# HGRN2 decay stage: whole score levels per insertion point, value products ahead of state products, output squares on VectorE

## The diff under test

Levels 0 to 3 go whole: level 0 ahead of step 2 and level 1 ahead of step 6 of slot 4, level 2 ahead of step 4 and level 3 ahead of step 7 of slot 5. Levels 0, 1 and 2 take only the first 64, 96 and 112 keys of a chunk, and the masked copies the same rows. In the outputs all 16 value products come first, with the start flag on the first chunk of each PSUM bank alone, and then the 7 state products, which accumulate. The squares of the outputs move from ScalarE to a VectorE multiplication directly behind the addition.

```diff
@@ -667,37 +667,35 @@
                     sp.wait_ge(slot_split, 5)
                     load_key_slot(sp, l)
 
+            def level_rows(L):
+                return P - (64 >> L) if L < 3 else P
+
             def pool_part(pool):
                 nc.gpsimd.memset(XP[:, 0:3], 0.0).then_inc(st_zero, 1)
                 nc.gpsimd.memset(SC[:, :, :, :], 0.0).then_inc(sc_zero, 1)
                 nc.gpsimd.memset(ST[:, :, :], 0.0).then_inc(st_zero, 1)
 
             def pe_part(pe):
-                def level(L, chunk):
-
-                    if chunk == 0:
-                        pe.wait_ge(ql_ready, 2 * (L + 1))
-                        if L >= 2:
-                            pe.wait_ge(sc_ready, 2 * (L - 1))
-                    for j in range(2):
-                        rows = slice(64 * j, 64 * j + 64)
-                        last = nc.tensor.matmul(ps[:, 4 + 2 * (L % 2) + j, chunk * 64:(chunk + 1) * 64],
-                                                KL[L % 2][rows, chunk * P:(chunk + 1) * P],
-                                                QL[L % 2][rows, chunk, :], start=True, stop=True)
-                    if chunk == NCH - 1:
-                        last.then_inc(level_done, 1)
+                def level(L):
+                    keys = level_rows(L)
+                    pe.wait_ge(ql_ready, 2 * (L + 1))
+                    if L >= 2:
+                        pe.wait_ge(sc_ready, 2 * (L - 1))
+                    for c in range(NCH):
+                        for j in range(2):
+                            rows = slice(64 * j, 64 * j + 64)
+                            last = nc.tensor.matmul(ps[0:keys, 4 + 2 * (L % 2) + j, c * 64:(c + 1) * 64],
+                                                    KL[L % 2][rows, c * P:c * P + keys],
+                                                    QL[L % 2][rows, c, :], start=True, stop=True)
+                    last.then_inc(level_done, 1)
 
                 def levels_0_1(k):
-                    for chunk in (2 * (k % 4), 2 * (k % 4) + 1):
-                        level(k // 4, chunk)
+                    if k in (2, 6):
+                        level(k // 4)
 
                 def levels_2_3(k):
-                    if 2 <= k < 6:
-                        for chunk in (2 * (k - 2), 2 * (k - 2) + 1):
-                            level(2, chunk)
-                    if k >= 6:
-                        for chunk in range(4 * (k - 6), 4 * (k - 6) + 4):
-                            level(3, chunk)
+                    if k in (4, 7):
+                        level(2 + k // 7)
 
                 pe.wait_ge(bank_free[1], 1)
                 project_slot(pe, 3, 3, 1, ahead=3)
@@ -714,8 +712,7 @@
                                             TI[:, half * HALF:(half + 1) * HALF], start=True, stop=True)
                 last.then_inc(diag_done, 1)
 
-                for c in range(NCH):
-                    level(4, c)
+                level(4)
 
                 pe.wait_ge(gate_loaded, 64)
                 pe.wait_ge(conv_step, 4)
@@ -727,16 +724,14 @@
 
                 def middle(k):
                     if k == 2:
-                        for c in range(NCH):
-                            level(5, c)
+                        level(5)
                         pe.wait_ge(gates_read, 1)
                         for half in range(2):
                             last = nc.tensor.matmul(ps[:, 2 + half, :], WA[:, :],
                                                     XC[:, half * HALF:(half + 1) * HALF], start=True, stop=True)
                         last.then_inc(rec_gate_done, 1)
                     if k == 4:
-                        for c in range(NCH):
-                            level(6, c)
+                        level(6)
                         pe.wait_ge(gates_read, 2)
                         for c in range(NCH):
                             last = nc.tensor.transpose(ps[:, 2 + c // 4, (c % 4) * P:(c % 4 + 1) * P],
@@ -763,18 +758,18 @@
 
                 def outputs(k):
                     if k == 2:
-                        pe.wait_ge(qe_ready, 1)
                         for c in range(NCH):
-                            if c >= 1:
-                                pe.wait_ge(st_ready, 2 * c)
-                                nc.tensor.matmul(ps[:, 6 + c // 4, (c % 4) * P:(c % 4 + 1) * P], ST[:, c - 1, :],
-                                                 bT[:, c * P:(c + 1) * P],
-                                                 start=True, stop=False, skip_group_check=True)
                             for j in range(2):
                                 rows = slice(64 * j, 64 * j + 64)
-                                last = nc.tensor.matmul(ps[rows, 6 + c // 4, (c % 4) * P:(c % 4 + 1) * P],
-                                                        VTOK[:, c, rows], SC[:, c, j, :],
-                                                        start=(c == 0), stop=True, skip_group_check=True)
+                                nc.tensor.matmul(ps[rows, 6 + c // 4, (c % 4) * P:(c % 4 + 1) * P],
+                                                 VTOK[:, c, rows], SC[:, c, j, :],
+                                                 start=(c % 4 == 0), stop=(c == 0), skip_group_check=True)
+                        pe.wait_ge(qe_ready, 1)
+                        for c in range(1, NCH):
+                            pe.wait_ge(st_ready, 2 * c)
+                            last = nc.tensor.matmul(ps[:, 6 + c // 4, (c % 4) * P:(c % 4 + 1) * P], ST[:, c - 1, :],
+                                                    bT[:, c * P:(c + 1) * P],
+                                                    start=False, stop=True, skip_group_check=True)
                         last.then_inc(o_done, 1)
                     if k == 5:
                         pe.wait_ge(osq_ready, 1)
@@ -870,9 +865,6 @@
                 act.wait_ge(root_ready, 1)
                 nc.scalar.activation(TH[:, :], TH[:, :], ACT.Sqrt).then_inc(root_ready, 1)
                 exp_and_ln()
-                act.wait_ge(o_ready, 1)
-                act.wait_ge(diag_done, 1)
-                nc.scalar.activation(bQ[:, :], bCUM[:, :], ACT.Square).then_inc(osq_ready, 1)
                 slot_hi(8)
                 act.wait_ge(oms_done, 1)
                 nc.scalar.activation(wide(bF[:, :]), pair(2), ACT.Ln, scale=1.0 / HD, bias=eps[:, 0:1])\
@@ -926,11 +918,12 @@
                         dve.wait_ge(sc_zero, 1)
                     else:
                         dve.wait_ge(sc_ready, 2 * L)
-                    m = LM[:, L * 64:(L + 1) * 64].rearrange("p (o b n) -> p o b n", o=1, n=n)
+                    keys = level_rows(L)
+                    m = LM[0:keys, L * 64:(L + 1) * 64].rearrange("p (o b n) -> p o b n", o=1, n=n)
                     for j in range(2):
-                        to = SC[:, :, j, :].rearrange("p c (b s n) -> p c b s n", s=2, n=n)[:, :, :, 1, :]
-                        of = ps[:, 4 + 2 * (L % 2) + j, :].rearrange("p (c b n) -> p c b n", c=NCH, n=n)
-                        nc.vector.copy_predicated(to, m.broadcast_to([P, NCH, 64 // n, n]), of)\
+                        to = SC[0:keys, :, j, :].rearrange("p c (b s n) -> p c b s n", s=2, n=n)[:, :, :, 1, :]
+                        of = ps[0:keys, 4 + 2 * (L % 2) + j, :].rearrange("p (c b n) -> p c b n", c=NCH, n=n)
+                        nc.vector.copy_predicated(to, m.broadcast_to([keys, NCH, 64 // n, n]), of)\
                             .then_inc(sc_ready, 1)
 
                 read(0, bF[:, :])
@@ -1042,6 +1035,9 @@
                 dve.wait_ge(od_ready, 1)
                 dve.wait_ge(o_done, 1)
                 nc.vector.tensor_tensor(wide(bCUM[:, :]), pair(3), wide(OD[:, :]), ALU.add).then_inc(o_ready, 1)
+                dve.wait_ge(o_ready, 1)
+                dve.wait_ge(diag_done, 1)
+                nc.vector.tensor_tensor(bQ[:, :], bCUM[:, :], bCUM[:, :], ALU.mult).then_inc(osq_ready, 1)
 
                 dve.wait_ge(root_ready, 2)
                 nc.vector.tensor_tensor(TI[:, :], TI[:, :], TH[:, :], ALU.mult).then_inc(rooted, 1)
```

## What the kernel has to compute

```python
SEQ, D_MODEL, DEPTH = 1024, 1024, 2
HG_HEADS = 4; HG_DK = 64; HG_DV = 64; HG_CHUNK = 64

def step(state, inp):                     # chunked_gated_recurrence, one chunk
    qc, kc, vc, gc = inp
    cum = jnp.cumsum(gc, axis=2)
    diff = cum[:, :, :, None, :] - cum[:, :, None, :, :]
    decay = jnp.where(incl, jnp.exp(jnp.where(incl, diff, 0.0)), 0.0)
    scores = jnp.einsum('bhtd,bhsd,bhtsd->bhts', qc, kc, decay)
    o = (jnp.einsum('bhts,bhse->bhte', scores, vc)
         + jnp.einsum('bhtd,bhde->bhte', qc * jnp.exp(cum), state))
    last = cum[:, :, -1, :]
    state = (jnp.exp(last)[..., None] * state
             + jnp.einsum('bhsd,bhse->bhde', kc * jnp.exp(last[:, :, None, :] - cum), vc))
    return state, o
...
o = rmsnorm(o, norm_g.reshape(HG_HEADS, HG_DV)).reshape(b, s, HG_HEADS * HG_DV)
return (o * jax.nn.silu(g.astype(jnp.float32))).astype(q.dtype)
```

## Baseline

| | before |
|---|---|
| time, median of 3 runs | 2530.76 us (2529.58 to 2531.31) |
| profiled execution | 2528.23 us, span 2526.3 us |
| busy PE / PEld / DVE / ACT / POOL | 98% / 78% / 65% / 37% / 38% |
| granted TensorE clock, mean | 0.995 |
| chain that ended last | PE 92%, DVE 5%, ACT 2%, issue 1% |
| of it the level products (L684) | 2.4% |
| of it the projections and other split products (L242) | 42% |

### Its profile

One profiled execution on the slowest core, in us unless ns is written; L12 is line 12 of the kernel. 1 busy time (PEld: TensorE's weight loads), 2 busy tenths in 40 slices (PEclk: granted clock), 3 DMA queues, 4 the chain that ended last, 5 costly groups with the idle time before them and its releaser, 6 DMA issues.

```text
span 2526.3 us, 32060 instructions
## 1 busy us (share of the span) xinstructions
PE 2486.2 (98%) x12772; PEld 1977.2 (78%) x12772; DVE 1635.4 (65%) x1773; ACT 925.6 (37%) x1342; POOL 955.2 (38%) x531
## 2 busy tenths in 40 slices
PE   8999999999999999999999999999999999999998
PEld 6777776777888888888877777667878888888887
DVE  6887358558766666655677863865696666665554
ACT  6354136635333333100244341565353333321003
POOL 2000420426655555433520014022475555545333
PEclk9999999999999999999999999999999999999998
DMA  5111110042222222522220111002322222234221
GB/s 184 34 43 18 50 30 2 1 150 75 93 92 78 81 92 75 200 100 100 100 68 9 52 34 38 18 1 93 100 75 92 84 76 92 78 127 153 100 101 67
DMA packets 208293, 193.22 MB, mean 76 GB/s; under 512 B 31249, under 2 KB 180881, under 8 KB 208146
## 3 DMA queue, kind: packets, MB, share of 16 engines
q1 hardware_dynamic: 208146, 191.17, 23.2%
HBM read 147.11 MB, written 44.04 MB: 76 GB/s over the span
## 4 chain that ended last, share of the span: by engine, by line
PE 92%; DVE 5%; ACT 2%; issue 1%; POOL 0%; SPq 0%; DMA 0%; DVEq 0%; ACTq 0%
PE ps L242 42%; PE ps L2053 31%; PE ps L1469 3%; PE ps L1446 3%; PE ps L684 2%; PE ps L1458 2%; PE ps L1917 2%; PE ps L1427 1%; DVE u_lo L298 1%; DVE u_t L2534 1%; PE ps L775 0%; PE ps L770 0%; PE ps L1505 0%; PE ps L1174 0%; PE ps L2323 0%
## 5 line engine op out<-in xcount | busy, mean ns | idle before, releaser
L2172 DVE TENSOR_TENSOR h<-ps,h 128x1024 f32<-128x1024 f32 x176 | 214.7, 1223 | 195.4 <-PE ps L242 193.1
L2014 POOL TENSOR_TENSOR w_a<-w_raw,w_a 128x512 fp32r<-128x512 f32 x110 | 178.0, 1626 | 316.5 <-ACT w_a L2004 316.5
L242 PE MATMUL ps<-u_hi,w_hi 128*128 128x512 f32 x864 | 283.6, 410 | 5.5 <-DVE u_lo L298 4.2
L242 PE MATMUL ps<-u_lo,w_hi 128*128 128x512 f32 x864 | 268.2, 392 | 0.0
L242 PE MATMUL ps<-u_hi,w_lo 128*128 128x512 f32 x864 | 267.8, 392 | 0.0
L2053 PE MATMUL ps<-u_b,w_a 128*128 128x512 f32 x1056 | 253.7, 390 | 0.0
L2053 PE MATMUL ps<-u_t,w_s 128*128 128x512 f32 x1056 | 249.2, 392 | 4.1 <-POOL w_s L2014 4.1
L2053 PEld LDWEIGHTS ps<-u_t,w_s 128*128 128x128 f32 x1056 | 199.2, 189 | 46.9 <-POOL w_s L2014 5.5
L2053 PEld LDWEIGHTS ps<-u_b,w_a 128*128 128x128 f32 x1056 | 198.4, 188 | 41.0
L242 PE MATMUL ps<-hidden_hi,down_lo 128*128 128x512 f32 x640 | 197.4, 390 | 0.0
L242 PE MATMUL ps<-hidden_hi,down_hi 128*128 128x512 f32 x640 | 197.3, 390 | 0.0
(11 more groups left out here) (383 smaller groups left out, 4881.6 us busy)
## 6 DMA issues: line engine op xcount, KB each, us to landing
w_raw<-w_gate SPq DMA_DIRECT2D x44, 512.0 KB, 3.7
w_raw<-w_up SPq DMA_DIRECT2D x44, 512.0 KB, 4.8
hidden_spill<-hidden_gate SPq DMA_DIRECT2D x44, 512.0 KB, 2.6
w_raw<-w_down SPq DMA_DIRECT2D x44, 512.0 KB, 4.5
hidden_back<-hidden_spill SPq DMA_DIRECT2D x44, 512.0 KB, 4.1
w_raw<-w_in SPq DMA_DIRECT2D x42, 512.0 KB, 3.9
h_spill<-h SPq DMA_DIRECT2D x32, 512.0 KB, 4.0
h<-h_spill SPq DMA_DIRECT2D x32, 512.0 KB, 8.1
```

What stands on the lines that cost most here:

```text
L242: last = nc.tensor.matmul(ps[:, bank0 + half, :], a, b[:, half * HALF:(half + 1) * HALF], start=(k == order[0] and n == 0), stop=(k == ord ...
L2014: nc.gpsimd.tensor_tensor(lo, src, hi.bitcast(F32), ALU.subtract).then_inc(w_lo, 1)
L2172: nc.vector.tensor_tensor(wide(h[:, m, :]), pair(p), wide(h[:, m, :]), ALU.add)\
```

## Forecast, written ahead of the run

TensorE was taken to bound the stage: 3.3 us from levels plus 2.0 from outputs less 0.4 of waiting, times four stages, gives 20 us. Predicted 2511 us, range 2505 to 2519.

## On the chip

Faster: a run takes 1.1% less time than it did.

| | before | after |
|---|---|---|
| time, median | 2530.17 us (2528.40 to 2531.31) | 2502.06 us (2501.29 to 2503.25) |
| ratio | 1 | 0.989, 95% interval 0.9873 to 0.9907 |
| busy PE / PEld / DVE / ACT | 98 / 78 / 65 / 37% | 98 / 79 / 65 / 37% |
| granted TensorE clock, mean | 0.995 | 0.995 |

The kernel is faster by 28.1 us, 1.1%.

A forecast was written before the change was run, and what follows sets the result against it.

The forecast's parts named there:

- the keys were counted as nothing: Decay stages, levels 0 to 2: shorter keys were forecast to gain nothing, since the 64 moving columns stay.
- switching between projection and level products: Decay stages, levels 0 to 3: 14 pieces become 4, ten switches fewer at about 0.33 us, 3.3 us a stage saved.
- the outputs: Outputs of each stage, 5.9 us long: grouping value and state products was forecast to save 2.0 us, 1.0 us at the least.
- seven round trips that become one: Outputs, between value and state products: seven round trips become one, at 0.33 us each as in the levels, 2.0 us saved.
- 0.17 us of idle before each change of form: Outputs on TensorE: 0.17 us of idle stands before each change of form; at that price alone 1.0 us is saved.
- the wait for the split of slot 8: Projection's last step: VectorE's added square, about 1.2 us ahead of the split, makes it wait up to 0.4 us a stage.
- The square's place: Squares of the outputs, moved to VectorE: ScalarE's square no longer has to fit behind its table load; no size given.

## Review

### Why the prediction was too cautious

**The main cause of the outcome.** The 28.1 us are TensorE's own time in the four decay stages, 100.90 us each before and 94.23 after. Undone one at a time, by the length of a stage: the grouping of levels 0 to 3 is worth 3.77 us, the shorter keys 1.54 us, and the order of the outputs 1.52 us, net of a wait that it brings. Together 6.83 us against 6.67 measured, so little is left for anything else. In whole times the kernel took 2518.8 us with the 14 pieces back, 2510.4 with all keys back and 2508.5 with the outputs interleaved again, against 2502.1.

**What failed: the keys were counted as nothing.** The prediction said that shorter keys would not help, since the 64 moving columns of each product stay. That took the moving operand for the pace. The pace was the weight load: with 64, 96, 112 and 128 weight columns and the same 64 moving columns, a level of 32 records took 1.08, 1.50, 1.72 and 1.93 us. The counter-test holds: with the moving columns cut from 64 to 32 in levels 3 to 6 a level of 128 weight columns took 1.91 us instead of 1.93. The three short levels gained 0.85 + 0.43 + 0.21 = 1.5 us a stage, 6 us in all; the forecast lacked them.

The starts of single records in the trace of the changed kernel show the rate. A level's records start in pairs, 7 ns apart, and the pairs follow each other after 58, 85, 98 and 112 ns, so that a record's own time, half of that, is 0.029, 0.043, 0.049 and 0.056 us. From 64 to 128 columns a pair takes (112 - 58) / 64 = 0.83 ns a column longer, at a granted clock of 0.995. Records of the state products, which fill all 128 rows, do not pair: their 14 loads of 128 columns take 1.56 us, 0.111 us each. With starts only 7 ns apart, this reads as two loads side by side, each at 0.83 ns a column, and not as loads one after the other at 0.42 ns, which a level's time divided by its records would suggest. That the two of a pair are the two heads, whose products lie on different halves of the rows, is read from the layout and not shown by a run. The Trainium skill states in "TensorE: Matmul & The Clock Gate", section "LDWEIGHTS (loading the stationary operand)", that a weight load takes about P / 1.2 ns, with P the columns and not the contraction dim; the traces agree in the columns and in the rate, 0.83 ns a column from pair to pair, while no run here varied the contraction dim alone.

**What held: switching between projection and level products costs, not the level products.** It was forecast as ten switches of 0.33 us, 3.3 us a stage. With the 14 pieces put back and the keys left short the ten cost 3.77 us, 0.38 each. The size was off because 0.33 us came from a whole level's 1.93 us spread over 32 records, which holds a switch-in itself; a record alone takes 0.056 us, not 0.060, and a piece of 0.81 us leaves 0.81 - 8 x 0.056 = 0.36 us. The last 0.02 us of the 0.38 are not placed. The Trainium skill's page "TensorEngine Tiling (Array Packing)", section "Key Properties", says "Changing tiling mode (not just tile) drains the TensorE". The weights here change from 128 rows by 128 columns to 64 rows and back, and the 0.36 us of a piece do not depend on how many columns the small ones have (64, 112 or 128), which fits; no run here watched a drain by itself.

**What held: the outputs.** Forecast 2.0 us a stage less, measured 2.4 (5.9 to 3.5). The forecast counted seven round trips that become one; they were eight, since the last value products lead back to the projection's form as well, and state products and projection share one form, 128*128, so that now only one is left. 2.4 / 7 is 0.34 us, near the price of a round trip between projection and levels: the price was sound, the count was one short. The forecast also read 0.17 us of idle before each change of form; the trace shows it only on leaving the value products, about half of the round trip's price, and 0.35 us on entering the first of them from the projection.

**What came for another reason: the wait for the split of slot 8.** The forecast was that the square, 1.2 us more on VectorE ahead of the split, would make TensorE's last step wait up to 0.4 us; no working was given for the 0.4. The step waits 0.79 us, but not because of the square. VectorE ends the square and then stands idle for 0.69 us, until ScalarE has the RG-LRU's square root. The split ends 41.82 us after the diagonal product's start before the change, 41.61 after it, and 41.62 with the square put back on ScalarE. What moved is TensorE: before, its last step started 1.40 us behind the split's end; the outputs became 2.4 us shorter and the split came 0.2 us earlier, so the step now has to wait 2.4 - 1.4 - 0.2 = 0.8 us. That a wait of this order was forecast is luck in its cause.

**The square's place.** It was right that the square on ScalarE would no longer fit. With the square put back there the kernel took 2505.4 us: TensorE waits 1.53 us for it a stage, as it stands behind the square root and a table load. On VectorE the square falls into time in which that engine waits for the root in any case, 1.93 us without the square and 0.69 with it, and so costs nothing there.

**Why the wait's price is not simply its length.** With the split moved one instruction ahead, the 0.79 us wait vanished in all four stages, but the kernel gained only 1.7 us, 2500.3. In the first pair's stage of each layer TensorE ran on and stood 0.84 us in the next stage for the split of slot 3, which came only 0.15 us earlier. Where the second pair's stage ends and the next part begins, a gain of about 1 us stayed.

By stage the corrected sum is 3.77 + 1.54 + 2.4 - 0.79 = 6.9 us, 27.7 us in all, beside 28.1 measured. The 20 us of the forecast lack 6 us of keys and 0.4 to 0.5 us a stage each on the switches and the outputs, less the same on the wait.

### What to carry to other kernels

Where products are small, compare the pace of their starts with the number of weight columns before the moving columns are taken for the cost: here each column of weights that a mask throws away anyway cost a pair of records 0.83 ns, while leaving out half of the moving columns gained nothing. Gather products of one shape: each round trip between shapes cost TensorE 0.34 to 0.38 us here, as much as six or seven records of a 128-column level. When TensorE is made faster, look for the engine whose chain stays where it was, since the next wait appears there, and one wait removed may only move it into the next stage. Before an added instruction is blamed for a wait, look whether its engine stands idle behind it.

### What was not expected of the hardware

A product with half the moving columns (64 rows, 128 weight columns, 32 instead of 64 columns) was no faster, 1.91 against 1.93 us for 32 records, while one with half the weight columns took 1.08 us. A pair of records, 64 rows each, loads two sets of weights in the time in which one product of full height loads one: 0.112 us a pair against 0.111 us for a load of the state products. Fewer than 64 weight columns were not tried. An fp32 record of the diagonal product moves 512 columns in 1.72 / 4 = 0.43 us, 0.84 ns a column; by that rate an estimate for 64 moving columns is 0.054 us a pair, close to the 0.058 us measured, so that still shorter keys would probably gain nothing.
